# Routing of a mixture of experts: the last tile's norm, the first block's scaling and one weight load are reordered

**Trace summary.** One profiled execution on the slowest core, in us unless ns is written; L12 is line 12 of the kernel. 1 busy time (PEld: TensorE's weight loads), 2 busy tenths in 40 slices (PEclk: granted clock), 3 DMA queues, 4 the chain that ended last, 5 costly groups with the idle time before them and its releaser, 6 DMA issues.

```text
span 2227.1 us, 24788 instructions
## 1 busy us (share of the span) xinstructions
PE 2088.1 (94%) x9230; PEld 1332.9 (60%) x9230; DVE 1177.5 (53%) x2107; ACT 455.9 (20%) x944; POOL 133.7 (6%) x175
## 2 busy tenths in 40 slices
PE   9999798999999999998999999999999999999882
PEld 4445445888888745444787588878855333333330
DVE  2785655766676523387787377776446221221114
ACT  2226530110000011225112454411010100000003
POOL 1000000000000000000000143300000010000000
PEclk9999899999999999999999999999999999999986
DMA  8127503322131313211122000042445999999995
GB/s 264 62 99 284 203 1 68 112 96 76 40 140 67 119 39 113 67 47 39 38 91 99 1 2 1 2 154 77 169 198 208 396 425 426 427 425 426 427 393 230
DMA packets 98605, 364.72 MB, mean 164 GB/s; under 512 B 9500, under 2 KB 18129, under 8 KB 86705
## 3 DMA queue, kind: packets, MB, share of 16 engines
q1 hardware_dynamic: 88929, 340.62, 39.9%
q0 software_dynamic: 9456, 22.38, 2.9%
q10 hardware_dynamic: 96, 0.08, 0.0%
HBM read 357.01 MB, written 17.57 MB: 168 GB/s over the span
## 4 chain that ended last, share of the span: by engine, by line
PE 79%; DVE 13%; DMA 4%; issue 2%; ACT 2%; SPq 0%; DVEq 0%; ACTq 0%; POOLq 0%
PE bank L768 52%; PE bank L1587 9%; PE bank L1580 6%; DMA mem<-in_w_up 3%; PE bank L834 3%; PE bank L1259 2%; PE bank L1010 1%; PE bank L1561 1%; PE bank L879 1%; PE bank L1599 1%; DVE mem L2211 1%; DVE mem L1714 1%; DVE mem L1709 1%; DVE mem L1713 1%; DVE mem L1710 1%
## 5 line engine op out<-in xcount | busy, mean ns | idle before, releaser
L768 PE MATMUL bank<-mem 128*128 128x256 f32 (+7 forms) x5048 | 1337.8, 426 | 18.5 <-ACT mem L2649 9.5
L768 PEld LDWEIGHTS bank<-mem 128*128 128x128 f32 (+2 forms) x5048 | 927.5, 190 | 382.7 <-issue 257.5
L1587 PE MATMUL bank<-mem 128*64 128x512 f32 x1152 | 261.9, 610 | 22.4 <-DMA mem<-in_w_up 10.0
L2649 ACT ACTIVATE mem<-bank 128x512 f32<-128x512 f32 (+4 forms) x277 | 140.3, 506 | 315.7 <-PE bank L768 152.3
L1587 PEld LDWEIGHTS bank<-mem 128*64 128x64 f32 x1152 | 84.1, 140 | 190.2 <-issue 178.5
L2585 DVE TENSOR_TENSOR mem<-mem,bank 128x512 f32<-128x512 f32 x19 | 13.1, 691 | 267.5 <-PE bank L1587 174.4
L834 PE MATMUL bank<-mem 128*128 128x128 f32 (+1 forms) x740 | 118.3, 291 | 35.2 <-DVE mem L1869 13.9
L834 PEld LDWEIGHTS bank<-mem 128*128 128x128 f32 (+1 forms) x740 | 86.5, 145 | 89.8 <-DVE mem L1869 39.4
L1580 PE MATMUL bank<-mem 128*128 128x512 f32 x288 | 127.0, 596 | 4.1 <-ACT mem L2965 4.1
L2783 ACT ACTIVATE mem<-bank 128x512 f32<-128x512 f32 (+1 forms) x62 | 36.3, 586 | 459.5 <-PE bank L768 457.7
L1580 PEld LDWEIGHTS bank<-mem 128*128 128x128 f32 x288 | 53.5, 189 | 73.7 <-issue 68.4
(11 more groups left out here) (377 smaller groups left out, 1747.4 us busy)
## 6 DMA issues: line engine op xcount, KB each, us to landing
mem<-in_w_gate SPq DMA_DIRECT2D x35, 2048.0 KB, 23.2
mem<-in_w_up SPq DMA_DIRECT2D x35, 2048.0 KB, 25.3
mem<-in_w_down SPq DMA_DIRECT2D x34, 2048.0 KB, 26.7
mem<-in_w_in SPq DMA_DIRECT2D x18, 2048.0 KB, 7.8
mem<-in_w_ada SPq DMA_DIRECT2D x12, 2048.0 KB, 8.3
mem<-in_w_out SPq DMA_DIRECT2D x4, 2048.0 KB, 14.3
mem<-in_w_ple_gate SPq DMA_DIRECT2D x2, 2048.0 KB, 7.8
mem<-in_w_br_att SPq DMA_DIRECT2D x2, 2048.0 KB, 9.2
```

The lines of the kernel that those rows point to most:

```text
L768: last = pe.matmul(o, l, r, start=(i == 0), stop=(i == len(pairs) - 1))
L1587: last_ = pe.matmul(o[here, :], lhs[:, k, here], w[:, k, cols], start=(k == 0), stop=(k == kk - 1))
L2649: C(act.activation(dst, src, ACT.Copy), act_free)
```

**Timings so far.**

- time before: 2230.78 us, median of 3 runs (2229.03 to 2232.99)
- profiled execution: 2228.89 us, its span 2227.1 us
- TensorE busy: 2088.1 us (94%)
- VectorE busy: 1177.5 us (53%)
- mean share of the DMA engines from 1728 to 1732 us: 0.51, 104 GB/s
- from 1740 to 1750 us: 1.01, 431 GB/s
- from 1800 to 1900 us: 1.01, 427 GB/s, TensorE busy for 97.25 of 100 us
- from 2100 to 2150 us: 0.99, 415 GB/s, TensorE busy for 40.84 of 50 us

**Computes.**

```python
def hier_moe(h, w_route_grp, w_route_exp, w_gate, w_up, w_down):
    p_grp = jax.nn.softmax((xt @ w_route_grp).astype(jnp.float32), axis=-1)
    top_gp, g_idx = lax.top_k(p_grp, 1)
    ...
    top_pe, e_local = lax.top_k(jax.nn.softmax(in_grp, axis=-1), EXPERT_TOPK)
    gates = top_pe / jnp.sum(top_pe, axis=-1, keepdims=True) * top_gp
    e_idx = g_idx * EXPERTS_PER_GROUP + e_local
    ...
    order = jnp.argsort(flat_e)
    ...
    def expert_block(args):
        xb, e = args
        hb = jax.nn.silu(xb @ w_gate[e]) * (xb @ w_up[e])
        return hb @ w_down[e]
    ...

def second_block(x, c, ...):
        ...
        x = layer_norm(alpha * x + (1.0 + gt1) * y, ln_g[l, 0], ln_b[l, 0])
        h = x * (1.0 + sc2) + sh2
        y = hier_moe(h, w_route_grp[l], w_route_exp[l], w_gate[l], w_up[l], w_down[l])
        x = layer_norm(alpha * x + (1.0 + gt2) * y, ln_g[l, 1], ln_b[l, 1])
```

**Modification.** Three pieces of work change their places; nothing is computed otherwise. The last tile's norm is cut in two: the reciprocal of its deviation stays, since the logits need it, and its two passes over 128 x 1024 values, and with them the signal to store the rows, come behind the choices and their sum (`both`), which TensorE's order product waits for. The fillers ahead of that product are 7 instead of 9. The scaling of the first block's rows comes five VectorE operations earlier, ahead of those that give each pair its slot. The first load into the eighth place waits for the last output product of the token mixer instead of for the four stores of the normalised rows.

```diff
--- before.py
+++ after.py
@@ -1520,14 +1520,15 @@
             mark["last rows turned"] = turned_at[NT - 1]
             route_constants()
             routed_rows(3)
-            for q in range(NT):
+            for q in range(NT - 1):
                 nxt[to_pe] += 1
                 mark["x normalised", q] = nxt[to_pe]
-            mark["x normalised"] = nxt[to_pe]
             mark["routed"] = done["dve"]
             b = bank("dve")
-            keep_clock(banks[4], 9)
+            keep_clock(banks[4], 7)
             to_wait(to_pe)
+            nxt[to_pe] += 1
+            mark["x normalised", NT - 1] = nxt[to_pe]
             pe.matmul(b[:, 0:(NT + 1) * 32], const("upper_strict"), flat(both_and_none), start=True, stop=False)
             for r in range(NT):
                 later = b[:, 32 * (r + 1):32 * (NT + 1)].rearrange("p (a b) -> p a b", b=32)
@@ -2416,9 +2417,10 @@
                 V(tt(w_by_row[:, :, 36 * j:36 * j + 36], w_route, inner(route_cols[:, j, :], 36), ALU.mult),
                   to_pe if j else None)
 
-            def normalised(q, g, b, signal):
-
-                invert(stat[:, 4 + q:5 + q])
+            def normalised(q, g, b, signal, inverted=False):
+
+                if not inverted:
+                    invert(stat[:, 4 + q:5 + q])
                 V(stt(x[:, q, :], x[:, q, :], stat[:, q:q + 1], g, ALU.add, ALU.mult))
                 V(stt(x[:, q, :], x[:, q, :], stat[:, 4 + q:5 + q], b, ALU.mult, ALU.add), signal)
 
@@ -2464,7 +2466,7 @@
             logits_taken(2)
             rows_taken(3)
             V(dve.tensor_copy(route_rows, take()[:, 0:72]), dve_free)
-            ln1(3)
+            invert(stat[:, 7:8])
             logits_taken(3)
             means, deviations = (inner(stat[:, j * NT:(j + 1) * NT], 36) for j in range(2))
             sums = logit_sum.rearrange("p (q e) -> p q e", q=NT)
@@ -2494,6 +2496,7 @@
                      hot[j][:, :, None, :].to_broadcast([P, NT, GROUPS, PER_GROUP]),
                      g_hot[:, :, :, None].to_broadcast([P, NT, GROUPS, PER_GROUP]), ALU.mult))
             V(tt(both, choice[0], choice[1], ALU.add), to_pe)
+            normalised(NT - 1, ln1_rows[:, 0, :], ln1_rows[:, 1, :], to_pe, inverted=True)
             first_two = members(SEQUENCE[0])
             first_two = slice(FIXED_AT[first_two[0]], FIXED_AT[first_two[1]] + 1)
             V(tt(first_pair, choice_all[:, :, :, first_two],
@@ -2506,6 +2509,15 @@
 
             V(stt(key, n_of_e, 32.0, const("key_bias"), ALU.mult, ALU.add))
             V(tt(pairs_of, over(key, EXPERTS), inner(key, EXPERTS), ALU.is_gt))
+            def x_in(n):
+                for hf in range(2):
+                    dve.wait_ge(xt_full, 2 * n + hf + 1)
+                    o = xgT[:, n % 2, 4 * hf:4 * hf + 4, :]
+                    b4 = banks[hf][:, :].rearrange("p (a b) -> p a b", a=4)
+                    tt(o, b4, inner(mod_rows[:, 1, 4 * hf:4 * hf + 4], P), ALU.mult).then_inc(x_scaled, 1)
+                    dve.wait_ge(x_scaled, 2 * n + hf + 1)
+                    tt(o, o, inner(mod_rows[:, 0, 4 * hf:4 * hf + 4], P), ALU.add).then_inc(xt_taken, 1)
+
             def slots_from(b, first, end, signal):
                 past_, at_ = slot_past[:, first:end], slice(first, end)
                 V(ts(past_, b, float(SEQ - EMPTY), -float(SEQ), ALU.is_ge, ALU.mult))
@@ -2532,23 +2544,14 @@
             V(stt(jump, jump, float(P), row_of, ALU.mult, ALU.subtract))
             V(stt(jump, jump, float(MAIN * P), past, ALU.add, ALU.subtract))
             V(tt(wide, rank, over(past, NT), ALU.is_ge))
+            dve.wait_ge(mod_back, 16)
+            x_in(0)
             V(tt(wide, wide, over(jump, NT), ALU.mult))
             V(tt(wide, wide, rank, ALU.add))
             V(tt(wide, wide, over(row_of, NT), ALU.add))
             V(tt(picked, choice_all, wide[:, None, :, :].to_broadcast([P, 2, NT, 32]), ALU.mult))
             V(dve.tensor_reduce(dest_all, picked.rearrange("p j a b -> p (j a) b"), AX.X, ALU.add))
 
-            def x_in(n):
-                for hf in range(2):
-                    dve.wait_ge(xt_full, 2 * n + hf + 1)
-                    o = xgT[:, n % 2, 4 * hf:4 * hf + 4, :]
-                    b4 = banks[hf][:, :].rearrange("p (a b) -> p a b", a=4)
-                    tt(o, b4, inner(mod_rows[:, 1, 4 * hf:4 * hf + 4], P), ALU.mult).then_inc(x_scaled, 1)
-                    dve.wait_ge(x_scaled, 2 * n + hf + 1)
-                    tt(o, o, inner(mod_rows[:, 0, 4 * hf:4 * hf + 4], P), ALU.add).then_inc(xt_taken, 1)
-
-            dve.wait_ge(mod_back, 16)
-            x_in(0)
             N2 = 2 * NT
             V(tt(ge, over(const("block_start"), N2), inner(dest_all, BLOCKS + 1), ALU.is_le))
             V(dve.tensor_reduce(count, ge[:, :, 1:BLOCKS + 1], AX.X, ALU.add))
@@ -3141,7 +3144,7 @@
 
             place_free = [(fast_full, 7 * N_FAST), (fast_full, 7 * N_FAST), item_done[len(items) - 3], (mixed_ready, 2),
                           (fast_full, 7 * N_FAST), item_done[len(items) - 1], item_done[len(items) - 1],
-                          (x_spilled, 16 * NT), (x_gathered, 16), (x_gathered, 16)]
+                          item_done[len(items) - 1], (x_gathered, 16), (x_gathered, 16)]
 
             first_known = next(i for i, (_, _, m) in enumerate(moe_loads) if m not in FIXED_AT)
```

**Effect.** New time over old: 1.0015, so close to no change.

| | before | after |
|---|---|---|
| median of 20 runs | 2230.28 us (2226.69 to 2233.9) | 2234.39 us (2229.83 to 2236.62) |
| ratio | | 1.0015 (95% interval 1.0009 to 1.0022) |
| span of the profiled execution | 2227.1 us | 2232.6 us |

The changed kernel is slower by 0.15%, which is 3.3 us (2.0 to 4.9 us by the interval); the two medians lie 4.1 us apart. Of the 5.5 us between the two profiled spans, 1.8 us lie ahead of the change: the product of the routing constants, on which all of it follows, starts at 1694.04 us before and at 1695.86 us after. Most of that is there long before the change: a long product that starts at 375.17 us before starts at 376.71 us after.

What follows compares the result with a forecast made beforehand. TensorE waits for VectorE's routing arithmetic, from the last logits to the slot masks. 0.2 us for the norm plus 1.5 us of VectorE's wait make 1.7 us, added to 2230.8: 2232.5 us, range 2229.3 to 2235.8.

Steps and rivals of the forecast that it cites:

- the norm: Last tile's two passes, moved behind the choices: the order product's copy starts near 1707.7 instead of 1707.51, 0.2 us lost.
- VectorE's wait: Ahead of scaling the first block's rows: VectorE waits some 1.5 us for the turned half, five operations coming after.
- the likeliest case: Whole kernel: time stays the same, chance 0.82, against faster 0.07 and slower 0.11.
- The step from the first block to the end: After the slot masks: DMA engines stay full until about 2150, so a shift reaches the end about one for one.
- The feared way to a clearly slower kernel: Last tile's store, just ahead of the gather, takes 7 us or more, pushing the gather 4 us back: about 2236.8 us.
- The early load of the eighth place: Eighth load, some 14 us earlier while two others fill the DMA engines: gives nothing but a quieter gather.

**Why the prediction was right about the waits and short of the time.**

The measured slowdown is 0.15% (1.0009 to 1.0022 as a ratio), about 3.3 us; 1.7 us were forecast. Its main cause is that the first block's rows are scaled five VectorE operations earlier, at a moment at which they are not yet turned, and that TensorE's clock falls behind the longer wait that this causes. With that scaling alone moved in the kernel before, the ratio was 1.0019 (1.0010 to 1.0028); with it alone put back in the changed kernel, 0.9996 (0.9987 to 1.0005). In the traces the first block's gate and up products end 3.77 us later than before, counted from the start of the product of the routing constants, just ahead of the moved norm. In this one execution of each kernel it consists of three parts:

- **0.22 us: the norm.** The prediction said that moving the last tile's norm would win nothing, since its logits come late and its passes then stand ahead of the copy of the order product. It gave 0.2 us of loss, and 0.22 us were found. The gap that the norm left was filled by a wait of 1.32 us for the logits' matmuls, and 1.36 us of earlier order product were lost again behind the passes.
- **1.86 us: VectorE's wait.** The prediction had VectorE wait some 1.5 us for the first turned half, and the five operations, which used to hide this time, come after it. The wait is 1.89 us: the prediction let the norm delay VectorE by 0.2 us but left TensorE's fillers in place, though they wait for VectorE too and started 0.23 us later, and the turned half came another 0.1 us later than estimated. TensorE's wait for the slot masks, which VectorE makes after those operations, grew from 0.95 to 2.85 us. TensorE's fillers ended VectorE's wait, as the prediction said: with 3 instead of 5 filler products it fell to 0.86 us.
- **1.70 us: TensorE's clock. This step was missing.** The prediction carried the delay of the slot masks to the end one for one and left the products behind it at their old length. But behind the longer wait the granted clock fell from 1.00 to a mean of 0.67 over the next 5.1 us, a mix of the two levels of 2.4 and 1.2 GHz, and the 48 gate and up matmuls took 12.24 instead of 10.54 us. With six filler matmuls in that wait the clock stayed at 1.00, the matmuls took 10.54 us, and the kernel was at 1.0004 (0.9995 to 1.0013) of the kernel before. The trace before held a sign of this price: from 1712 to 1716 us the granted clock was 0.68 in the fillers ahead of the turns.

So the forecast of 1.7 us was less than half of the 3.77 us: of the 2.1 us that it lacks, 1.70 are the clock's and nearly all the rest belongs to VectorE's wait. The prediction named a shift too small to matter as the likeliest case and 2232.5 us as the time; 2234.39 us were measured, inside the range, with a difference still under 0.2%. That the time lies so near owes something to luck: the forecast was added to 2230.8 us, the median of three runs, and the kernel before came to 2230.28 us in twenty, so that the medians differ by 4.1 us where 1.7 were forecast.

The Trainium skill, "TensorE: Matmul & The Clock Gate", Part 1 on the clock gate, says that "the default state is throttled, and activity releases the throttle". The trace agrees: with only the scaling moved, the slot product ran at 0.50 behind a wait of 2.85 us, and in the changed kernel the clock was at 0.50 from 1730 to 1733 us and at 1.00 again from 1733.5 us, while the matmuls ran on; with fillers in that wait it stayed at 1.00.

The step from the first block to the end held. The last down product ends 494.30 us after the constants' product before and 497.95 us after the change, 3.65 us later, against 3.77 us at the first block. In the four kernels made to part the causes, delays of 0.47 to 4.96 us at that place reached this end within 0.9 us. The DMA engines are at 1.01 from 1740 to 1800 us in both kernels, and the products of the last blocks wait for weights (one load of up weights holds 40.87 us of the chain after, one 39.92 us before). A reading that fits, and that no run isolates, is that whatever delays the first release of a place delays the stream: the next gate load, which waits for such a release, is issued 3.78 us later than before. From 1728 to 1736 us the DMA engines stood at 0.33 and 0.11 in the changed kernel, where it waits for that release; before at 0.51 and 0.91.

The feared way to a clearly slower kernel didn't come. The prediction feared a store of 7 us or more that holds the gather back by 4 us. The late store of the last tile did become what the gather waits for (4.28 us), but the gather was issued 4.81 us after the store, only 1.0 us later than before, and landed by 1717.67 us, while TensorE's fillers ran until 1718.99 us. It landed within 3.5 us of its issue, before within 4.8, with the DMA engines at 0.29 instead of 0.58 during the fillers. (The feared time was given as 2236.8 us; 4 us on top of 2232.5 would be 2236.5.) The early load of the eighth place and the late store were not run by themselves; together with the moved norm, with the scaling in its old place, they changed no time that the runs tell from zero.

**What to carry to other kernels.**

Moving work on an engine forward pays only if its inputs are there by then; in a strict order of operations, an early wait pushes everything behind it back, and a wait that the old place hid becomes visible on the critical path. When a TensorE wait grows, read the granted clock of the stretch behind it: here the products that followed lost 1.70 us, almost as much as the wait had grown, and fillers in the wait gave that part back. And a pass taken off one wait must be followed to the next: here the 1.36 us that it won came back as a loss ahead of the following product's copy.

**What had not been expected of the hardware.**

The same wait of 2.85 us was paid for differently. In the changed kernel the slot product behind it still ran at full clock (1.94 us) and the fall came later, so 1.7 us were lost. In the two kernels with only the scaling moved and with fewer fillers the clock had fallen before the wait ended: the slot product took 3.60 us and the 48 matmuls 12.01 and 12.10 us, together 3.1 and 3.2 us more than at full clock. A wait of 0.95 us, in the kernel before and with the scaling put back, cost no clock.

The wait ahead of a fall need not be that long. In the kernel before, TensorE was lightly loaded from 1708 to 1712 us, around a wait of 1.18 us, and the clock fell there too. The columns are stretch, length, busy time and instructions of PE, PEld, DVE, ACT and POOL, granted clock, DMA share and GB/s:

```profile
1708.00:1712.00 4.00, 2.54 (x19) 1.43 (x19) 3.76 (x8) 0.00 (x0) 0.63 (x1) 0.89 0.86 324
1712.00:1716.00 4.00, 4.00 (x8) 1.65 (x7) 3.45 (x18) 0.00 (x0) 0.46 (x1) 0.68 0.56 224
```

The ten filler matmuls there took 6.25 us; eighteen of the same form had taken 7.97 us shortly before, at a granted clock of 1.00. The changed kernel has the same fall (0.73 over its ten fillers, as in the kernel before), so it makes no difference between the two, but these slow fillers are what VectorE's early scaling then waits for.
